# A two-layer decoder trunk on 8 cores: the triangular inverses of the delta rule solved to 16 rows by substitution and joined to 32 by products

## The chip, the cores and the metric

The kernel runs on all 8 cores of one Trainium2 chip. Every core runs the same program on its own tokens; nothing is exchanged between cores. The metric is the device time of the slowest core in microseconds (us). Engines: TensorE (PE in the profile, PEld is its weight load), VectorE (DVE), ScalarE (ACT), GpSimd (POOL), and SyncE (SP), which here only issues transfers.

## The reference, cut to what matters

Two layers over 1024 tokens of width 1024: layer 0 is a gated DeltaNet with 8 heads, layer 1 sliding-window attention. The change touches layer 0 alone:

```
q, k, v = conv + silu of x @ w_in, per head (128 wide)
lmat = where(strictly lower, (beta k) k^T * decay, 0)        # per head and chunk
uw   = triangular_solve(lmat, rhs, lower, unit_diagonal)     # (I + lmat)^-1 rhs
for n in chunks:                                             # a scan with a state
    v_new = u - w @ state
    o     = q_dec @ state + qk @ v_new
    state = state * exp(g_last) + k_dec^T @ v_new
y = (rmsnorm(o) * silu(z)) @ w_out ;  x = layernorm(alpha * x + y)
```

The kernel uses chunks of 128 tokens. So each head has 8 matrices of 128x128, lower triangular with ones on the diagonal, whose inverses are wanted.

## The kernel before

**Work of layer 0.** Each core projects up to 1024 tokens on q, k and v of 8 heads. Weights and activations are split in a high and a low part, so a product is three TensorE passes (`project`, L775: 128x512, for q 128x260). A slice of weights comes by DMA, ACT makes the high part (L538) and DVE the low part (L547). A projected tile goes PE, ACT (`evacuate`, L1139 and L1143), DVE (the convolution, `piece`, L1356), ACT (tanh, L1150), DVE (L1373). For each head h:

- `turn_keys` and `key_products` (L828, L836, PE), `decays` (L1193, ACT, which waits for the decay mask that POOL makes at L700), `matrices` (L1450, DVE) leave the 8 matrices in nT.
- SP moves the four 32x32 diagonal blocks of each matrix to DRAM (L645, `blocks_in`), and back to 128 partitions (L651, `blocks`), since GpSimd wants one small block per partition group.
- POOL inverts the 32 blocks of the head side by side by forward substitution: 31 steps m of a product (L730, rank) and an addition (L733, inverse). Each waits for the one before. After m = 3 comes the decay mask of head h+1 (`mask_decay`, L700), after the last step `scale_values` (L706), which waits for the turned values of head h.
- SP scatters the inverses to DRAM (L630, `blocks_out`) and on to the diagonal of xT (L637).
- `level` joins 32-blocks to 64 and then 128 rows on PE in four products (L869; L874 and L876; L880; L884), with copies on ACT (L1229, L1230, L1235) and DVE (L1504 to L1506, L1511) between them. Before the first, DVE transposes three blocks (kind "X", L1497 to L1499).
- The scan has 8 steps. One goes PE `with_state` (L895), DVE resid (L1519), PE `solve` (L909), ACT v_new (L1242), PE `update` (L923; L918 and L920 in the last two steps), DVE state (L1530). Even and odd heads have their own state, so two scans can run beside each other.

After the projections come the gate products Z (`gate_project`, L790) and, once the outputs of the heads are normalised and turned (`turn_outputs`, L936), the output product (`out_head`, L947, 16 calls of six matmuls). Layer 1 starts after its last one.

**What sets the order.** Each engine works its own queue in order and waits on semaphores. `plan()` runs at build time: `steps_of_first_layer()` lists every step with a cost, what it depends on and a queue, and the plan takes, again and again, the step that could start first, with the rank of its queue to break ties. It gives PE, ACT and DVE their orders (PE_PLAN, ACT_PLAN, DVE_PLAN). POOL and SP have orders written by hand: for each head SP does gather, load, then the scatter of the head before. TILE_ORDER gives the order of the 24 projected tiles.

## Time and profile before

| | us |
|---|---|
| median of 3 runs (lowest, highest) | 530.67 (529.9, 531.93) |
| the profiled execution | 530.58 |
| its span on the slowest core, number 5 | 528.7 |
| spans of the 8 cores | 514.7 to 528.7 |
| mean granted TensorE clock on core 5 | 0.932 of full |

Times in the rows are from the start of the span of core 5. Nine tenths of the span are in busy TensorE records, but a record at the half clock counts as busy for twice as long. An engine's idle time matters where TensorE's queue waits for it.

### The profile page before, as it was taken

To read this page: it belongs to the slowest core of one execution; us is meant where nothing else is said; L and a number is where in the kernel's file an instruction comes from. 1 tells how busy PE (TensorE), PEld (TensorE's weight loads), DVE (VectorE), ACT (ScalarE), POOL (GpSimd) and SP (SyncE) were. 2 spreads that over 40 slices of the span, in tenths; PEclk is the share of its full clock that TensorE was granted. 3 is DMA by queue.
4 is the path that set the end of the run, shared out by engine and by line. 5 is a ranking of instruction groups with operands and counts; after the bars stand their busy time and mean duration, and the time that the engine had idled before them with its cause. 6 is when DMAs were issued, how large, how long until landed. Compare 5 with 4: busy or idle time off the path is not lost.

```text
span 528.7 us, 9246 instructions; the slowest of 8 cores (514.7 to 528.7 us)
## 1 busy us (share of the span) xinstructions
PE 456.7 (86%) x3137; PEld 373.1 (71%) x3137; DVE 387.7 (73%) x759; ACT 258.6 (49%) x702; POOL 285.0 (54%) x610
## 2 busy tenths in 40 slices
PE   0899979998977899899999999989489876869983
PEld 0567868876966688778888887768378764657962
DVE  0677797868834786987898989896655548997864
ACT  1576646536614447357456466443423423746740
POOL 2001148878868588588388888788300012395810
PEclk9999989999997999999999999978759968998978
DMA  6724245361251440550641613734717335665411
GB/s 189 222 77 126 83 133 164 120 140 41 51 139 42 130 100 11 171 131 24 168 119 60 161 51 105 190 97 128 210 42 262 98 79 171 218 183 152 133 41 40
DMA packets 51358, 63.48 MB, mean 120 GB/s; under 512 B 30256, under 2 KB 35952, under 8 KB 51312
## 3 DMA queue, kind: packets, MB, share of 16 engines
q10 hardware_dynamic: 14880, 34.15, 21.2%
q1 hardware_dynamic: 36432, 28.75, 20.3%
q8 instruction: 25, 0.41, 0.3%
q14 instruction: 21, 0.17, 0.1%
HBM read 56.03 MB, written 6.85 MB: 119 GB/s over the span
## 4 chain that ended last, share of the span: by engine, by line
PE 46%; DVE 17%; POOL 12%; DMA 11%; ACT 6%; issue 5%; ACTq 1%; SPq 1%; DVEq 0%; POOLq 0%
PE ps L775 16%; POOL rank L730 6%; POOL inverse L733 5%; PE ps L947 4%; DMA v_tok<-in_xt 4%; DMA blocks<-blocks_in 3%; DVE conv L1356 3%; DVE w_lo L547 3%; PE ps L909 3%; PE ps L1097 3%; PE ps L923 2%; PE ps L895 2%; PE ps L790 2%; PE ps L991 2%; DMA w_raw<-in_wa 1%
## 5 line engine op out<-in xcount | busy, mean ns | idle before, releaser
L775 PE MATMUL ps<-act_hi,w_hi 128*128 128x512 f32 (+1 forms) x320 | 123.2, 385 | 7.3 <-DVE w_lo L547 3.7
L775 PE MATMUL ps<-act_hi,w_lo 128*128 128x512 f32 (+1 forms) x320 | 124.3, 388 | 0.0
L775 PE MATMUL ps<-act_lo,w_hi 128*128 128x512 f32 (+1 forms) x320 | 123.9, 387 | 0.0
L730 POOL TENSOR_TENSOR rank<-inverse,blocks 128x60 f32<-128x60 f32 (+24 forms) x248 | 97.3, 392 | 46.2 <-DMA blocks<-blocks_in 27.9
L733 POOL TENSOR_TENSOR inverse<-inverse,rank 128x60 f32<-128x60 f32 (+24 forms) x248 | 93.6, 377 | 19.4
L1356 DVE SCALAR_TENSOR_TENSOR conv<-xs,convw,conv 128x512 f32<-128x512 f32 (+1 forms) x120 | 89.0, 741 | 8.8 <-ACT xs L1143 6.5
L538 ACT ACTIVATE w_hi<-w_raw 128x512 fp32r<-128x512 f32 x132 | 76.3, 623 | 33.4 <-PE ps L775 10.2
L547 DVE TENSOR_TENSOR w_lo<-w_raw,w_hi 128x512 fp32r<-128x512 f32 x102 | 71.5, 728 | 13.4 <-ACT w_hi L538 13.0
L775 PEld LDWEIGHTS ps<-act_hi,w_hi 128*128 128x128 f32 x320 | 61.3, 192 | 16.9 <-DVE w_lo L547 4.7
L775 PEld LDWEIGHTS ps<-act_hi,w_lo 128*128 128x128 f32 x320 | 61.3, 192 | 7.8
L775 PEld LDWEIGHTS ps<-act_lo,w_hi 128*128 128x128 f32 x320 | 61.1, 191 | 8.1
L547 POOL TENSOR_TENSOR w_lo<-w_raw,w_hi 128x512 fp32r<-128x512 f32 x30 | 40.7, 1390 | 31.0 <-ACT w_hi L538 31.0
L1242 ACT ACTIVATE v_new<-ps,sc_cj 128x128 f32<-128x128 f32 x64 | 23.5, 367 | 64.2 <-PE ps L909 63.3
L1150 ACT ACTIVATE th<-conv 128x512 f32<-128x512 f32 (+1 forms) x40 | 23.4, 586 | 26.4 <-DVE conv L1356 25.0
L700 POOL TENSOR_SCALAR_AFFINE_SELECT decay<-decay 128x1024 f32<-128x1024 f32 x8 | 9.4, 1173 | 48.3 <-DMA decay<-gc_rows 47.3
L909 PE MATMUL ps<-resid,xT 128*128 128x128 f32 x112 | 25.7, 314 | 9.2 <-DVE resid L1519 9.0
L1519 DVE SCALAR_TENSOR_TENSOR resid<-ps,sc_nexp,v_tok 128x128 f32<-128x128 f32 x56 | 19.5, 347 | 18.4 <-PE ps L895 18.0
L1139 ACT ACTIVATE conv<-ps,convw 128x512 f32<-128x512 f32 (+1 forms) x40 | 25.5, 636 | 15.4 <-DVE kT L1373 5.7
L1530 DVE SCALAR_TENSOR_TENSOR state<-state,sc_elast,ps 128x128 f32<-128x128 f32 x48 | 16.5, 344 | 22.2 <-PE ps L923 21.7
L923 PE MATMUL ps<-v_new,k_dec 128*128 128x128 f32 x112 | 24.8, 307 | 9.0 <-ACT v_new L1242 9.0
L909 PEld LDWEIGHTS ps<-resid,xT 128*128 128x128 f32 x112 | 20.4, 204 | 16.2 <-DVE resid L1519 13.4
L923 PEld LDWEIGHTS ps<-v_new,k_dec 128*128 128x128 f32 x112 | 20.9, 207 | 13.7 <-ACT v_new L1242 11.0
(232 smaller groups left out, 930.2 us busy)
## 6 DMA issues: line engine op xcount, KB each, us to landing
w_raw<-in_w_tiles ACTq DMA_DIRECT2D x24, 512.0 KB, 3.8
w_raw<-in_wb SPq DMA_DIRECT2D x16, 512.0 KB, 4.6
blocks<-blocks_in SPq DMA_DIRECT2D x32, 128.0 KB, 3.1
v_turn<-v_tok ACTq DMA_DIRECT2D x8, 512.0 KB, 2.7
v_tok<-v_turn ACTq DMA_DIRECT2D x32, 128.0 KB, 3.3
w_raw<-in_wa ACTq DMA_DIRECT2D x8, 512.0 KB, 4.1
w_raw<-in_a_w_out ACTq DMA_DIRECT2D x8, 512.0 KB, 3.9
w_raw<-in_b_w_out SPq DMA_DIRECT2D x8, 512.0 KB, 3.7
```

The source lines that it names most:

```text
L538: act.activation(w_hi[ring_slot(n)][:, cut], w_raw[raw_slot(n)][:, cut], ACT.Copy).then_inc(S["s_whi"], 1)
L547: low = eng.tensor_tensor(w_lo[ring_slot(n)][:, cut], w_raw[raw_slot(n)][:, cut], w_hi[ring_slot(n)][:, cut].bitcast(F32), ALU.subtract)
L730: inner.next(pool.tensor_tensor(part, x[:, 0:rows, m:m + 1].broadcast_to([P, rows, w]), blocks[:, m:m + 1, m + 1:32].broadcast_to([P, rows ...
L733: last = pool.tensor_tensor(x[:, 0:rows, m + 1:32], x[:, 0:rows, m + 1:32], part, ALU.add)
L775: mm = pe.matmul(ps[:, g % 2, 0:WIDTH[g]], lhs[:, k * P:(k + 1) * P], rhs[:, k, cols], start=(i == 0), stop=(i == GROUP - 1))
L909: pe.matmul(scan.y.rearrange("p (a i) -> p a i", a=4), xT[h % 2][:, c, :], rhs, start=True, stop=True).then_inc(S["s_y" + scan.tail], 1)
L923: pe.matmul(scan.su, k_dec[h % KEY_RING][:, c, :], scan.v_new, start=True, stop=True)\
L947: mm = pe.matmul(ps[:, OUT_BANKS[t][half], :], (oT_hi, oT_lo)[part][:, h, t * P:(t + 1) * P], w, start=(h == 0 and i == 0), stop=(h == GH ...
L1139: act.activation(conv[b][:, :], ps[:, g % 2, CONV_K if kind == "q" else 0:WIDTH[g]], ACT.Copy, scale=convw[:, CONV_K - 1, tile:tile + 1])
L1150: act.activation(th[:, 0:conv[b].shape[1]], conv[b][:, :], ACT.Tanh).then_inc(S["s_th"], 1)
L1242: act.activation(scan.v_new, scan.y, ACT.Copy, scale=sc["cj"][:, h, b:b + 1])\
L1356: ins = dve.scalar_tensor_tensor(conv[b][:, :], xs[b][:, first:first + wide], convw[:, k, tile:tile + 1], conv[b][:, :], ALU.mult, ALU.add)
```

## The change

Substitution on POOL stops at diagonal blocks of 16 rows: 15 steps m in place of 31, over both 16-blocks of a 32-block at once (a dimension of 2 is added to the operands). The tile `inverse` holds these 16-blocks with zeros between them, as one compact tile of 128 partitions. It is reset from a blank copy in DRAM by a DMA, where POOL used memsets.

The 32-block that the next steps need is then made by two products on PE: `join_halves` 0 and 1, each 32 matmuls of 16 columns, with a transpose on DVE ahead (kind "T"), a copy on ACT between (u16) and a copy plus two transposes on DVE behind (kind "X"). This is done in `xc`, a compact tile with the 32 columns of each diagonal block. `level` 1 reads xc; xT gets its diagonal blocks from xc by four DMAs (`place_inverse`), for which `level` 3 waits. The loads and scatters are one DMA each where they were four. SP's order now comes from the plan (SP_PLAN). TILE_ORDER, the ranks of the queues and the costs in the plan are new.

```diff
-    "k0 k1 v0 q0 q1 v1 k2 q2 k3 v2 q3 v3 "
-    "k4 v4 k5 q4 v5 q5 k6 k7 v6 q6 q7 v7").split()]
+    "k0 k1 k2 q0 v0 q1 v1 v2 q2 k3 k4 q3 "
+    "v3 q4 k5 v4 v5 k6 k7 v6 q5 q6 v7 q7").split()]
...
-                for g in range(4):
-                    sp.dma_start(blocks[32 * g:32 * g + 32, :, :], blocks_in[h % 2]).then_inc(S["s_pb"], 16)
+                sp.dma_start(all_rows, blocks_in[h % 2].partition_broadcast(4)).then_inc(S["s_pb"], 16)
...
-                for g in range(4):
-                    sp.dma_start(blocks_out[h % 2][:, g:32:4, :], inverse[h % 2][32 * g:32 * g + 32, :, :]).then_inc(S["s_pout"], 16)
+                sp.dma_start(blocks_out[h % 2].rearrange("k (j g) i -> g k j i", g=4), solved_rows).then_inc(S["s_pout"], 16)
+            def gather_inverse(h):
+                sp.wait_ge(S["s_pout"], 16 * (h + 1))
+                if h:
+                    sp.wait_ge(S["s_lv"], 4 * (h - 1) + 2)
+                    sp.wait_ge(S["s_xt"], 64 * h)
+                sp.dma_start(xc[:, :, :], blocks_out[h % 2].rearrange("(c b) j i -> (b j) c i", b=4)).then_inc(S["s_xc"], 16)
+                if h + 1 < GH:
+                    sp.dma_start(solved_rows, blank).then_inc(S["s_xi"], 16)
...
-                for m in range(31):
-                    w, rows = 31 - m, m // 4 + 1
+                for m in range(15):
+                    w, rows = 15 - m, m // 4 + 1
...
+            def join_halves(h, i):
+                if i == 0:
+                    pe.wait_ge(S["s_bt"], h + 1)
+                    if h:
+                        pe.wait_ge(S["s_xl"], 2 * h)
+                else:
+                    pe.wait_ge(S["s_bu"], h + 1)
+                for c in range(NT):
+                    for b in range(4):
+                        rows = slice(32 * b, 32 * b + 32)
+                        if i == 0:
+                            mm = pe.matmul(ps[rows, LEVELS, 16 * c:16 * c + 16], nT[h % 2][32 * b:32 * b + 16, c, rows],
+                                           xr[32 * b:32 * b + 16, c, 0:16], start=True, stop=True)
+                        else:
+                            mm = pe.matmul(ps[rows, LEVELS, P + 16 * c:P + 16 * c + 16], u16[rows, c, :],
+                                           xc[rows, c, 16:32], start=True, stop=True)
+                mm.then_inc(S["s_bl"], 1)
...
+                elif kind == "T":
+                    dve.wait_ge(S["s_xc"], 16 * (h + 1))
...
+                    dve.transpose(xr[:, :, 0:32], xc[:, :, :]).then_inc(S["s_bt"], 1)
                 elif kind == "X":
...
-                    dve.transpose(xr[0:32, :, 0:32], x[0:32, :, 0:32])
-                    dve.transpose(xr[64:96, :, 0:32], x[64:96, :, 64:96]).then_inc(S["s_xr"], 1)
-                    dve.transpose(xr[32:64, :, 32:64], x[32:64, :, 32:64])
+                    dve.wait_ge(S["s_bl"], 2 * (h + 1))
+                    dve.tensor_copy(xc[:, :, 16:32], ps[:, LEVELS, P:2 * P].rearrange("p (c j) -> p c j", c=NT))\
+                       .then_inc(S["s_xb"], 1)
+                    dve.wait_ge(S["s_xb"], h + 1)
+                    dve.transpose(xr[:, :, 0:32], xc[:, :, :]).then_inc(S["s_xr"], 1)
+                    dve.transpose(xr[32:64, :, 32:64], xc[32:64, :, :])
```

**The place on PE of the first level of head 0.** Before, the first join of head 0 (`level` 0, L869) stands behind 302 wide matmuls of the projection and 72 of q:

```order
L775 MATMUL ps<-act_hi,w_hi 128x512
L775 MATMUL ps<-act_lo,w_hi 128x512
L869 MATMUL ps<-xr,nT 32x32 x16
L775 MATMUL ps<-act_hi,w_lo 128x512
L775 MATMUL ps<-act_hi,w_hi 128x512
L775 MATMUL ps<-act_lo,w_hi 128x512
```

In the change the two new products (L909, L912) stand behind 222 wide ones and 48 of q, with the products of the query of head 1 between them:

```order
L820 MATMUL ps<-act_hi,w_lo 128x512
L909 MATMUL ps<-xr,nT 32x16 x32
L890 MATMUL ps<-ident,qT 128x128 x2
L893 MATMUL ps<-qT,kT 128x128 x2
L820 MATMUL ps<-act_hi,w_hi 128x512
L820 MATMUL ps<-act_lo,w_hi 128x512
L912 MATMUL ps<-xc,u 32x16 x32
L820 MATMUL ps<-act_hi,w_lo 128x512
```

So the first join of the program has moved ahead of 80 wide matmuls and 24 of q.

**The stretch on PE between the last Z product and the first output product.** Before, 41 rows behind the last L790 and before the first L947; from the seventh of them on (a step of the scan of head 6, then the levels of head 7 begin between the next steps):

```order
L895 MATMUL ps<-state,kT 128x128
L909 MATMUL ps<-resid,xT 128x128
L923 MATMUL ps<-v_new,k_dec 128x128
L869 MATMUL ps<-xr,nT 32x32 x16
L895 MATMUL ps<-state,kT 128x128
L874 MATMUL ps<-xT,uT 32x32 x2
L876 MATMUL ps<-uT,xT 32x32
```

In the change this stretch has 13 rows, and holds only steps of the scans of heads 6 and 7 (L958, L972, L986 are what L895, L909, L923 were, L1010 is the output product):

```order
L972 MATMUL ps<-resid,xT 128x128
L981 MATMUL ps<-state,qT 128x128
L983 MATMUL ps<-v_new,aT 128x128
L986 MATMUL ps<-v_new,k_dec 128x128
L958 MATMUL ps<-state,kT 128x128
L972 MATMUL ps<-resid,xT 128x128
L986 MATMUL ps<-v_new,k_dec 128x128
L958 MATMUL ps<-state,kT 128x128
L999 MATMUL ps<-ident,o_all 128x128 x4
L972 MATMUL ps<-resid,xT 128x128
L986 MATMUL ps<-v_new,k_dec 128x128
L1010 MATMUL ps<-w_hi,oT_hi 128x512
```

The levels of head 7 and most of the scan of head 6 have moved up between the Z products, and under three steps of the scan of head 7 are left with nothing beside them.

**The transfers of SP.** Before (the first decays, gather and load of head 0, then gather and load of head 1 and the scatter and placing of head 0, and so on):

```order
L512 DMA decay<-gc_rows 128x1024
L645 DMA blocks_in<-nT 32x8x32 x4
L651 DMA blocks<-blocks_in 32x1024 x4
L645 DMA blocks_in<-nT 32x8x32 x4
L651 DMA blocks<-blocks_in 32x1024 x4
L630 DMA blocks_out<-inverse 256x1x32 x4
L637 DMA xT<-blocks_out 32x8x32 x4
```

In the change, in the middle of the program (gather of head 4, xc and blank for head 3, load of head 4, placing of head 3, scatter of head 4; the semaphores that SP waits for stand in brackets):

```order
L645 DMA blocks_in<-nT 32x8x32 [waits s_m]
L645 DMA blocks_in<-nT 32x8x32 x3
L666 DMA xc<-blocks_out 128x8x32 [waits s_xt,s_lv,s_pout]
L668 DMA inverse<-blank 128x256
L653 DMA blocks<-blocks_in 128x1x1024 [waits s_inv,s_pin]
L678 DMA xT<-xc 32x8x32 [waits s_y1,s_xb]
L678 DMA xT<-xc 32x8x32 x3
L658 DMA blocks_out<-inverse 4x256x32 [waits s_inv]
```

The load is one transfer of 512 KB whose source is 4 times the same 128 KB (`partition_broadcast(4)`), the scatter one whose target has 4 as its first dimension, and one more trip (xc) stands between inverse and join.

## Rows read from the trace of the kernel before

**Rows 1.** The page, parts 1 and 2: busy time; 40 slices of 13.2 us.
```profile
PE 456.7 (86%) x3137; PEld 373.1 (71%) x3137; DVE 387.7 (73%) x759; ACT 258.6 (49%) x702; POOL 285.0 (54%) x610
PEclk9999989999997999999999999978759968998978
```
**Rows 2.** Windows: stretch, length, busy us (xinstructions) by engine, TensorE clock, DMA share, GB/s.
```profile
core 5: us, PE busy (x) PEld busy (x) DVE busy (x) ACT busy (x) POOL busy (x), PEclk, DMA share, GB/s
71.20:74.80 3.60, 0.04 (x1) 0.04 (x1) 3.56 (x7) 0.42 (x1) 2.63 (x7) 0.92 0.22 90
155.80:161.50 5.70, 0.06 (x1) 0.00 (x0) 1.30 (x3) 2.73 (x11) 4.58 (x15) 0.83 0.16 24
159.60:166.40 6.80, 4.88 (x38) 3.65 (x40) 2.91 (x6) 4.05 (x12) 5.54 (x17) 0.50 0.00 0
...
346.10:349.20 3.10, 1.32 (x7) 0.88 (x6) 3.10 (x7) 2.31 (x5) 2.63 (x7) 1.00 0.11 13
...
350.70:360.90 10.20, 10.15 (x94) 7.84 (x96) 6.95 (x13) 4.19 (x10) 8.69 (x20) 0.50 0.32 106
367.40:378.00 10.60, 7.40 (x38) 5.68 (x37) 9.46 (x21) 5.00 (x12) 2.87 (x11) 1.00 0.76 225
378.00:398.50 20.50, 15.55 (x150) 12.42 (x150) 9.95 (x28) 5.01 (x13) 4.49 (x3) 0.50 0.27 77
...
422.40:432.60 10.20, 8.15 (x25) 6.29 (x26) 4.51 (x15) 1.92 (x7) 1.77 (x2) 0.50 0.41 103
```
**Rows 3.** POOL in time: start, us, line, operands, [idle before <-releaser].
```profile
146.17 0.54 POOL L733 TENSOR_TENSOR inverse<-inverse,rank 128x8 f32<-128x8 f32 x1
...
155.04 0.24 POOL L730 TENSOR_TENSOR rank<-inverse,blocks 128x31 f32<-128x31 f32 x1 [3.48 <-DMA blocks<-blocks_in]
...
157.65 1.09 POOL L700 TENSOR_SCALAR_AFFINE_SELECT decay<-decay 128x1024 f32<-128x1024 f32 x1
```
**Rows 4.** ACT in time, at 159 us.
```profile
158.77 1.86 ACT L1193 ACTIVATE decay<-decay,sc_ngc 128x128 f32<-128x128 f32 x6 [7.26 <-POOL decay L700]
...
161.12 0.35 ACT L1242 ACTIVATE v_new<-ps,sc_cj 128x128 f32<-128x128 f32 x1
```
**Rows 5.** ACT in time: v_new in two steps of one scan, nothing beside them on PE.
```profile
373.66 0.37 ACT L1242 ACTIVATE v_new<-ps,sc_cj 128x128 f32<-128x128 f32 x1
...
377.42 0.37 ACT L1242 ACTIVATE v_new<-ps,sc_cj 128x128 f32<-128x128 f32 x1 [0.23 <-PE ps L909]
```
**Rows 6.** PE in time: level 0 of head 0; first and next after level 1 of head 3.
```profile
120.44 0.39 PE L775 MATMUL ps<-act_hi,w_hi 128*128 128x512 f32 x1
120.66 0.39 PE L775 MATMUL ps<-act_lo,w_hi 128*128 128x512 f32 x1
120.98 0.69 PE L869 MATMUL ps<-xr,nT 32*32 32x32 f32 x32
121.60 0.50 PE L775 MATMUL ps<-act_hi,w_lo 128*128 128x512 f32 x1
...
244.17 0.22 PE L874 MATMUL ps<-xT,uT 32*32 32x32 f32 x2
...
244.80 0.39 PE L775 MATMUL ps<-act_hi,w_hi 128*128 128x260 f32 x1
```
**Rows 7.** Who waited for whom: PE at the levels, whole span.
```profile
PE ps L874 <- ACT uT L1230: 1.0, 1, 1.0
...
PE ps L880 <- DVE xT L1506: 0.5, 1, 0.5
...
PE ps L869 <- DVE xr L1498: 0.3, 1, 0.3
...
PE ps L884 <- ACT uT L1235: 0.2, 1, 0.2
```
**Rows 8.** SP in time: gather and load of head 0, then its scatter and placing.
```profile
63.03 1.80 SPq L645 DMA_DIRECT2D blocks_in<-nT  x4
67.63 1.70 SPq L651 DMA_DIRECT2D blocks<-blocks_in  x4
...
107.04 2.57 SPq L630 DMA_DIRECT2D blocks_out<-inverse  x4
115.77 1.80 SPq L637 DMA_DIRECT2D xT<-blocks_out  x4
```
**Rows 9.** POOL in time: first and last of the 62 operations of head 0's inverse.
```profile
71.70 0.42 POOL L730 TENSOR_TENSOR rank<-inverse,blocks 128x31 f32<-128x31 f32 x1 [16.20 <-DMA blocks<-blocks_in]
...
75.33 1.35 POOL L700 TENSOR_SCALAR_AFFINE_SELECT decay<-decay 128x1024 f32<-128x1024 f32 x1
...
104.52 0.69 POOL L733 TENSOR_TENSOR inverse<-inverse,rank 128x8 f32<-128x8 f32 x1
```
**Rows 10.** Transfers: line, count, size, median us from issue to landing.
```profile
blocks_out<-inverse SPq DMA_DIRECT2D x32, 32.0 KB, 3.1
xT<-blocks_out SPq DMA_DIRECT2D x32, 32.0 KB, 2.5
```
**Rows 11.** Transfers of SP's queue, 67.6:71.7: packets, MB, share of 16 engines.
```profile
q1 hardware_dynamic: 192, 0.52, 44.6%
```
**Rows 12.** The same for 186.5:190.8.
```profile
q1 hardware_dynamic: 1254, 0.55, 55.7%
```

More of the change, by code:

```diff
@@ L116 @@
 FIRST = 3
-START, LATENCY, FETCH = 31.0, (0.1, 0.31), 4.5
+START, LATENCY = 31.0, (0.1, 0.31)
+LANDING = {"fetch": 4.5, "decays": 4.8, "vout": 4.0, "vin": 4.0, "gather": 3.7, "load": 2.6, "scatter": 2.6, "inverse": 2.5, "place": 2.2, "L": 0.35, "B": 0.35}
 def steps_of_first_layer():
@@ L199, in steps_of_first_layer @@
             add("act", "decays", ("decays", h + 1, 0), 0.1, ("dve", "KK", h, 1))
[L200 to L203 removed]
+        add("sp", "into", ("gather", h, 0), 1.8, ("dve", "KK", h, 1))
+        add("sp", "into", ("load", h, 0), 0.5, ("sp", "gather", h, 0), h and ("pool", "inv", h - 1, 1))
@@ L283, in plan @@
                 continue
-            ready = max([free.get(key[0], START)] + [ends[d] + (FETCH if d[1] in ("fetch", "decays", "vout", "vin") else LATENCY[key[0] == "pe"]) for d in after])
+            ready = max([free.get(key[0], START)] + [ends[d] + LATENCY[key[0] == "pe"] + (LANDING.get(d[1], 0) if d[0] != "dve" and (d[0], d[1][0]) not in (("act", "L"), ("act", "B")) else 0) for d in after])
             if best is None or (round(ready, 3), rank) < best[0]:
@@ L693, in _ @@
                 steps.next(pool.memset(xT[q // 2][:, 4 * (q % 2):4 * (q % 2) + 4, :], 0.0))
+            steps.next(pool.memset(inverse[:, :], 0.0))
+            steps.wait()
+            for g in range(4):
+                steps.next(pool.memset(inverse[32 * g:32 * g + 32, g:256:36], 1.0))
+            steps.wait()
+            steps.next(pool.memset(u16[:, :, 16:32], 0.0))
+            steps.wait()
+            for b in range(4):
+                steps.next(pool.tensor_copy(u16[32 * b:32 * b + 32, :, 16:32], ident[32 * b:32 * b + 32, 32 * b + 16:32 * b + 32]
+                                            .unsqueeze(1).broadcast_to([32, NT, 16])))
+            steps.wait()
             inner = Link(pool, S["s_pool"])
@@ L710, in _ @@
             mask_decay(0)
+            inner.wait()
             for h in range(GH):
[L713 to L721 removed]
                 pool.wait_ge(S["s_ak"], h + 1)
```

145 lines of the change are left out of this document (85 added, 60 removed).

## The prediction

> **What bounds the kernel now.** I read the page first: TensorE's records fill 86% of the span, and POOL, which inverts the blocks, only 54% [rows 1]. So the first answer is that a shorter inverse hides. The second reading is of windows, for what TensorE loses. It loses time in two ways: it waits, or it works at the half clock of 1.2 GHz, where a busy microsecond is worth half. Four places in layer 0 stand out [rows 2]. At 155.8 it waits 5.6 of 5.7 us, and its 4.9 busy us up to 166.4 are at half clock. At 346.1 it waits 1.8 of 3.1 us, and the 10.15 busy us from 350.7 are at half clock. From 367.4 to 398.5 it is busy 22.95 of 31.1 us, 15.55 of them at half clock. At 422.4 there is one more half-clock stretch.
>
> The third reading is of the queues at 156 us, to see whose fault it is. POOL ends the inverse of head 1 at 146.7, gets the blocks of head 2 only at 155.0, and the decay mask stands four steps further on, at 157.65 [rows 3]. ACT waits 7.26 us for that mask, and the v_new of the scan stands behind it in ACT's queue, so the scan stops, and TensorE with it [rows 4]. That is POOL's lateness reaching TensorE through two queues.
>
> **The change part by part**, against the profiled execution's own 530.6 us (the median of the runs shown is 530.67, the same).
>
> *POOL.* 30 operations in place of 62 for each head. The inverse of head 0 takes 71.70 to 105.21, with a mask of 1.35 inside [rows 9]: 32.2/62 = 0.52 us for each operation and the gap behind it. 30 of them and the mask are 16.9 us, 16.6 less than before. POOL does 8 heads, so some 130 us leave it, but they lie beside TensorE. What counts is where TensorE stood waiting.
>
> *The stop at 156 us.* POOL is past head 1 well before and the mask no longer waits. Gained: 5.6 of waiting and 4.88/2 = 2.4 of slow clock, 8.0.
>
> *346 to 361 us.* Here the scan of head 5 runs beside too few Z products. In the new order it lies among projections. Gained 1.8 + 10.15/2 = 6.9.
>
> *367 to 398 us.* The work done is worth 7.40 + 15.55/2 = 15.2 us of 31.1, so 15.9 are lost. Between the last Z and the first output product the order had 41 rows, now 13: under three steps of head 7's scan remain bare. A bare step takes 377.42 - 373.66 = 3.76 us [rows 5], and I take 1.1 of it as products (16 of them fill some 6.0 of the 7.40 busy us, the last Z aside). What stays is 2.7 x 2.66 = 7.2, and I leave 3 for a slow clock behind it. Gained 15.9 - 10.2 = 5.7.
>
> *The end of layer 0.* The half clock at 422.4 costs 8.15/2 = 4.1, and 2.0 are waits [rows 2]. The last head's scan, normalising and turning still end the layer, so I count 3.5 of the 6.1. The four gains are 24.1 us.
>
> *The products.* 16 new calls on TensorE, each 32 matmuls of 16 columns, two records each. Level 0 of head 0 (16 matmuls, 32 records) moves the next product from 120.98 to 121.60: 0.62 us. Level 1 (24 matmuls, 48 records, same tiles of 32) takes 244.17 to 244.80: 0.63 [rows 6]. So three matmuls in a group cost what two do. A call of 64 records is between 0.62 and 64/48 x 0.63 = 0.84 if groups of four behave alike, and 1.24 at worst at level 0's rate. I take 0.75, near the closer row: 16 x 0.75 = 12.0 us, all on the path, as TensorE is full there. (Ends 9.9 and 19.8.)
>
> That row also stands against a rule. The Trainium skill (TensorE: Matmul & The Clock Gate, "Back-to-back issue gap") gives matmuls of up to 64 columns a floor of about 25 ns from one to the next. By it, as an estimate, a call would be 64 x 25 ns = 1.6 us, the 16 calls 25.6, and the forecast 13.6 us higher. The measured 13 ns for a record here speaks against the floor, and the sum goes by the measurement.
>
> *Handing over.* 32 levels cost TensorE 2.0 us of waits [rows 7], as the plan fills them. 16 more calls: +1.0. DVE gets a transpose over 128 partitions and a copy for each head, under 1 us beside a queue with 73% of its time busy [rows 1]; ACT a small copy. Both beside. If their queues were late, the price is that of the rival below. SP's blank transfer and the third trip (xc) are in the chain of the next point; behind a late xc wait the next load and the next gather, and the placing waits only for level 3, three handovers later.
>
> *Head 0's inverse comes too late for its new place.* TensorE reaches the first new product 80 wide matmuls and 24 of q sooner. A wide one is 0.23 us (120.44 to 120.66 [rows 6]), q half of it: 21.3 us. Without the wait of 3.6 at 71.2 [rows 2], which belonged to a weight slice of the old order, that is 120.98 - 21.3 - 3.6 = 96.1. The chain starts where it did: gather at 63.03, load at 67.63 [rows 8]. With one issue instead of four the blocks land at about 71, the inverse ends at 87.9. The scatter took 8.7 us here (107.04 to 115.77, 1.9 of it later issues) and 3.1 in the median, the next trip 2.5 [rows 8, 10], a transpose 0.4: ready at 94 to 98.5, if the merged transfers spread over 16 engines as the old ones did. They may not: their first dimension is 4, and no transfer in the trace has one under 32. If four engines carry them: the load's window has 0.446 x 16 x 4.1 = 29 engine-us [rows 11], 1.8 over 16 engines and 7.3 over 4, so +5.5. The scatter's 1024 packets of 128 B are some 13 ns each (55.7% of 16 x 4.3 us = 38, less 102 packets of 4 KB at 0.23, over 1152 [rows 12]): 0.8 over 16, 3.3 over 4, +2.5. Ready then at 102 to 106.5. So TensorE waits between 0 and 10 us, and as no row decides, I take the middle, 5.5.
>
> **Sum:** 530.6 + 12.0 - 24.1 + 1.0 + 5.5 = **525.0 us**.
>
> **The rivals.**
>
> *All handed over in time (516).* Head 0 is in time (-5.5) and the bare steps leave no slow clock (-3). For it: levels wait only 2.0 us now [rows 7]. Against: the chain of head 0 is within 2 us of its place at best.
>
> *Narrow transfers (536), slower.* The transfers run on four engines and every head's inverse is 8 us later. It decides where the order leaves under some 38 us of TensorE work between a head's key products and its join. By the order, heads 3 and 6 have 35 us, the others 43 to 58. Head 0 costs 10 instead of 5.5 (+4.5), heads 3 and 6 some 2.5 each (+5), and the clock falls behind a wait as it did at 159.6, +1: 525.0 + 10.5 = 535.5. What speaks for it in the rows is the 4 in front of both shapes; against it that the trace has no such transfer.
> The Trainium skill (DMA: Bandwidth & Descriptors, "Why a DMA increments its semaphore by 16 and not by 1") states that the outermost dimensions of both sides set how many engines a transfer gets, the largest number up to 16 that divides both; here that is 4. No run so far shows it.
>
> *Queues hold each other (543), slower.* DVE and ACT wait in order for T, B and X. Where a wait for xc comes too early in DVE's queue, convolutions and state updates stand behind it, as v_new stood behind the decays. At 2.3 us for each of 8 heads this is +18. It decides where DVE has no slack to catch up; its 73% speak against it.
>
> *It does nothing.* If no wait of TensorE was POOL's, the products alone would give 543; the queues at 156 us speak against that for one place at least.
>
> **How the numbers follow.** Forecast 0.42; all in time 0.17; narrow 0.26; queues or nothing gained 0.15. About 0.5% (2.7 us) is what a measurement of this kernel can tell from no change: faster is under 528.0, slower over 533.3. Around 525 the unsure terms (products -2 to +8, head 0 -5.5 to +4.5, gains +/-4) put 0.32 of the 0.42 under 528.0 and 0.09 within. With 0.17 and 0.04 of the narrow case: faster 0.53. Same: 0.09, 0.07 of narrow, 0.01: 0.17. Slower: 0.30. The range takes the first two cases and narrow with its own spread, and leaves the ends of the last: 512 to 541.
>
> **What would show it.** Right: no ACT wait near 7 us for L749's mask; the new calls at 0.6 to 0.85 us each from start to the next product; 30 operations of POOL in some 16 us for head 0; under 9 us of waits between the last Z and the first output product; TensorE waiting a few us before the first new call near 96 us. Narrow is right if load and scatter land in over 6 and 5 us and the waits before the calls of heads 0, 3 and 6 hold the loss. The forecast is wrong in its base if waits and slow clock in layer 0 do not shrink by about 24 us, or if a call costs over 1 us.

## The result, and the profile after

The changed kernel takes **556.0 us** (median of 4 runs, 551.53 to 558.15), the kernel before 531.3 in the same comparison: a ratio of 1.0478 with a 95% interval of 1.0425 to 1.0531, slower. The forecast was 525.0, its range ended at 541. The profiled execution took 558.02 us, its slowest core (2) has a span of 556.3. Some executions of a kernel are slow ones, with the cores of one die at a lower clock, so every time of a run below is the median of its other executions, and every ratio is made without the slow ones.

The page of the kernel after, parts 1, 2 and 4, in the layout of [rows 1]; slices of 13.9 us, and the last two rows are the chain of work that ended last, by engine and by line:

```profile
PE 462.2 (83%) x4161; PEld 378.9 (68%) x4161; DVE 380.5 (68%) x767; ACT 259.4 (47%) x710; POOL 175.9 (32%) x324
PE   0999979399795999999899799499597697977983
PEclk9999998699798799999999899699799799899988
PE 32%; DMA 32%; POOL 13%; DVE 12%; issue 5%; ACT 3%; SPq 2%; ACTq 1%; DVEq 0%; POOLq 0%
```

POOL did what was asked of it: 175.9 us in 324 instructions for 285.0 in 610. But TensorE's row now has dips in which it does nothing, and a third of the chain is transfers. Who waited for whom on TensorE, the same view as [rows 7], then on DVE and ACT (us in total, times, longest):

```profile
PE ps L909 <- DVE xr L1567: 37.4, 7, 8.7
PE ps L972 <- DVE resid L1596: 5.6, 4, 4.3
...
DVE xr L1567 <- DMA xc<-blocks_out: 42.3, 7, 10.2
```

L909 is the first join product, L1567 the transpose T ahead of it, and T waits for the trip back, xc. Seven of eight heads wait there; in [rows 7] no head waited over 1.0 us for a level. Behind several of these waits TensorE works at the half clock of 1.2 GHz: so it does from 106.9 on, behind the 8.7 us of head 0. Windows of the kernel after, columns as in [rows 2]:

```profile
98.20:106.90 8.70, 0.06 (x1) 0.00 (x0) 0.46 (x2) 0.00 (x0) 0.00 (x0) 0.72 0.60 149
106.90:110.00 3.10, 3.06 (x72) 2.62 (x72) 3.03 (x5) 0.77 (x5) 1.06 (x1) 0.50 0.27 78
155.80:161.50 5.70, 5.70 (x107) 4.49 (x102) 3.14 (x8) 4.33 (x15) 4.61 (x15) 1.00 0.09 16
194.00:199.00 5.00, 5.00 (x40) 4.04 (x41) 3.48 (x8) 3.44 (x14) 0.00 (x0) 1.00 0.26 80
346.10:361.40 15.30, 7.39 (x150) 5.73 (x149) 4.78 (x13) 1.59 (x5) 0.00 (x0) 0.67 0.55 134
424.10:437.00 12.90, 9.30 (x39) 6.91 (x38) 10.03 (x25) 5.29 (x13) 0.00 (x0) 0.74 0.74 172
437.00:474.20 37.20, 28.27 (x133) 22.94 (x131) 23.74 (x50) 15.19 (x32) 1.39 (x2) 0.91 0.62 192
```

The stop at 156 us is gone (5.70 busy of 5.70, for 0.06). At 346 us, where 6.9 us were to be won, the join of head 6 waits instead.

Now the transfers. SP in time for head 0, to be read beside [rows 8], with the load of head 3, which has nothing in its way, and POOL's first steps behind those two loads:

```profile
64.43 0.66 SPq L653 DMA_DIRECT2D blocks<-blocks_in  x1
...
88.48 0.56 SPq L658 DMA_DIRECT2D blocks_out<-inverse  x1
89.16 2.17 SPq L653 DMA_DIRECT2D blocks<-blocks_in  x1
93.19 0.38 SPq L666 DMA_DIRECT2D xc<-blocks_out  x1
...
191.26 0.56 SPq L653 DMA_DIRECT2D blocks<-blocks_in  x1
```

```profile
75.50 0.53 POOL L775 TENSOR_TENSOR rank<-inverse,blocks 128x30 f32<-128x30 f32 x1 [23.03 <-DMA blocks<-blocks_in]
...
87.74 0.72 POOL L778 TENSOR_TENSOR inverse<-inverse,rank 128x8 f32<-128x8 f32 x1
...
201.28 0.42 POOL L775 TENSOR_TENSOR rank<-inverse,blocks 128x30 f32<-128x30 f32 x1 [11.22 <-DMA blocks<-blocks_in]
```

The load of head 0 takes 11.1 us until POOL works with it (64.43 to 75.50), that of head 3 takes 10.0, where it took 4.1 before (67.63 to 71.70, [rows 8, 9]). The inverse itself takes 13.0. The scatter takes 4.7 (88.48, and xc is issued at 93.19). In the stretch 194 to 199 only that load of head 3 moves:

```profile
q1 hardware_dynamic: 98, 0.40, 25.7%
```

98 packets of 4 KB keep 25.7% of 16 engines busy, that is 4.1 engines: four work all the time and twelve rest. Such a transfer is called narrow below, and one that uses all 16 wide. A packet is 0.257 x 16 x 5.0 / 98 = 0.21 us, and the 32 packets of each of the four engines 6.7 us. The Trainium skill's rule on how many engines a transfer gets (DMA: Bandwidth & Descriptors, "Why a DMA increments its semaphore by 16 and not by 1") said four here, and the trace agrees.

And the row that neither the forecast nor its rival had: what stood behind the load of head 1 (89.16) on those four engines. Transfers issued in 93 to 103, size, and us from issue to landing:

```profile
v_turn<-v_tok ACTq DMA_DIRECT2D x1, 512.0 KB, 10.7
w_raw<-in_w_tiles ACTq DMA_DIRECT2D x1, 512.0 KB, 8.8
xc<-blocks_out SPq DMA_DIRECT2D x1, 128.0 KB, 13.2
inverse<-blank SPq DMA_DIRECT2D x1, 128.0 KB, 13.9
```

The medians of the eight xc and v_turn, from the page:

```profile
v_turn<-v_tok ACTq DMA_DIRECT2D x8, 512.0 KB, 5.6
...
xc<-blocks_out SPq DMA_DIRECT2D x8, 128.0 KB, 2.9
```

This xc took 13.2, and the wait of 8.7 at the join of head 0 is that. The trace also has the time at which each of the 16 engines was done with its part of a transfer, and there the four engines can be seen. For xc, twelve parts land at 96.3 to 97.7 and the last four at 105.1 to 106.4. The load ahead of it lands on its four engines at 103.4 to 104.3, 15.1 us after its issue. A transfer of another queue (v_turn, issued by ACT at 93.75) was held as well: twelve parts at 97.2 to 98.5, four at 103.0 to 104.5. In a3 below, where the load is wide, the 16 parts of xc all land within 3.1 us (94.1 to 97.2).

The held v_turn reaches POOL too. It is the first leg of the values of head 0, for which the scaling waits, and the inverse of head 1 stands behind that scaling and begins only at 113.04:

```profile
108.94 2.07 POOL L755 TENSOR_TENSOR v_tok<-v_tok,sc_rk 128x1024 f32<-128x1024 f32 x1 [20.49 <-DMA v_tok<-v_turn]
```

### The profile page after: what moved, and what is told of

Same layout as the page of the kernel before. It is cut to its first block, busy times and chain, and to the rows that moved or that the text cites. A ratio compares the mean times of both kernels' runs of the same rounds, so it can differ in the third digit from the quotient of the medians.

```text
span 556.3 us, 11015 instructions; the slowest of 8 cores (541.0 to 556.3 us)
## 1 busy us (share of the span) xinstructions
PE 462.2 (83%) x4161; PEld 378.9 (68%) x4161; DVE 380.5 (68%) x767; ACT 259.4 (47%) x710; POOL 175.9 (32%) x324
## 4 chain that ended last, share of the span: by engine, by line
PE 32%; DMA 32%; POOL 13%; DVE 12%; issue 5%; ACT 3%; SPq 2%; ACTq 1%; DVEq 0%; POOLq 0%
PE ps L820 10%; DMA blocks_out<-inverse 8%; DMA blocks<-blocks_in 7%; DMA xc<-blocks_out 7%; POOL rank L775 6%; POOL inverse L778 6%; PE ps L1010 3%; PE ps L835 3%; PE ps L1162 2%; DMA w_raw<-in_a_w_out 2%; DMA state<-in_wa 2%; PE ps L804 2%; DMA blocks_in<-nT 2%; DVE w_lo L560 2%; DMA v_turn<-v_tok 2%
## 5 line engine op out<-in xcount | busy, mean ns | idle before, releaser
L820 PE MATMUL ps<-act_hi,w_lo 128*128 128x512 f32 (+1 forms) x320 | 126.4, 395 | 0.7 <-issue 0.7
L820 PE MATMUL ps<-act_hi,w_hi 128*128 128x512 f32 (+1 forms) x320 | 125.7, 393 | 0.0
L560 DVE TENSOR_TENSOR w_lo<-w_raw,w_hi 128x512 fp32r<-128x512 f32 x102 | 67.4, 689 | 15.9 <-ACT w_hi L551 15.8
L775 POOL TENSOR_TENSOR rank<-inverse,blocks 128x24 f32<-128x24 f32 (+10 forms) x120 | 43.7, 364 | 79.1 <-DMA blocks<-blocks_in 70.9
L755 POOL TENSOR_TENSOR v_tok<-v_tok,sc_rk 128x1024 f32<-128x1024 f32 x8 | 15.9, 1983 | 131.4 <-DMA v_tok<-v_turn 131.4
L1313 ACT ACTIVATE v_new<-ps,sc_ssk 128x128 f32<-128x128 f32 x64 | 23.0, 365 | 54.3 <-PE ps L972 54.2
L778 POOL TENSOR_TENSOR inverse<-inverse,rank 128x24 f32<-128x24 f32 (+10 forms) x120 | 42.8, 357 | 9.4
L909 PE MATMUL ps<-xr,nT 16*32 16x16 f32 x512 | 7.4, 199 | 37.4 <-DVE xr L1567 37.4
L909 PEld LDWEIGHTS ps<-xr,nT 16*32 16x32 f32 x512 | 6.6, 133 | 40.3 <-DVE xr L1567 40.1
L1567 DVE STREAM_TRANSPOSE xr<-xc 128x256 f32<-128x256 f32 x8 | 3.5, 440 | 42.3 <-DMA xc<-blocks_out 42.3
L1607 DVE SCALAR_TENSOR_TENSOR state<-state,sc_elast,ps 128x128 f32<-128x128 f32 x48 | 16.5, 343 | 17.6 <-PE ps L986 17.5
L972 PE MATMUL ps<-resid,xT 128*128 128x128 f32 x112 | 23.7, 297 | 5.6 <-DVE resid L1596 5.6
```

Source lines behind the costliest of these rows:

```text
L560: low = eng.tensor_tensor(w_lo[ring_slot(n)][:, cut], w_raw[raw_slot(n)][:, cut], w_hi[ring_slot(n)][:, cut].bitcast(F32), ALU.subtract)
L775: inner.next(pool.tensor_tensor(part, solved[:, :, 0:rows, m:m + 1].broadcast_to([P, 2, rows, w]), near[:, :, m:m + 1, m + 1:16].broadcast ...
L778: last = pool.tensor_tensor(solved[:, :, 0:rows, m + 1:16], solved[:, :, 0:rows, m + 1:16], part, ALU.add)
L820: mm = pe.matmul(ps[:, g % 2, 0:WIDTH[g]], lhs[:, k * P:(k + 1) * P], rhs[:, k, cols], start=(i == 0), stop=(i == GROUP - 1))
L972: pe.matmul(scan.y.rearrange("p (a i) -> p a i", a=4), xT[h % 2][:, c, :], rhs, start=True, stop=True).then_inc(S["s_y" + scan.tail], 1)
L1313: act.activation(scan.v_new, scan.y, ACT.Copy, scale=sc["cj"][:, h, b:b + 1])\
```

## The experiments

The theory (N): the load, now one transfer with a first dimension of 4, is the loss, by its length and by holding four engines. Rivals: the new order puts the joins too early (O); products and handovers cost it (P). "Both in four" below is the changed kernel with load and scatter issued as four transfers each; the c, d, e and p runs and g1 are edits of it, f1, g2 and g3 edits of the change itself. The kernel before ran at 528.9 beside the a and b runs, 530.0 beside c, d and p1, 528.5 beside e, f and p2, 528.3 beside g.

**a1_load_four**, load alone in four.

```diff
-                sp.dma_start(all_rows, blocks_in[h % 2].partition_broadcast(4)).then_inc(S["s_pb"], 16)
+                for g in range(4):
+                    sp.dma_start(all_rows[32 * g:32 * g + 32, :, :], blocks_in[h % 2]).then_inc(S["s_pb"], 16)
-                pool.wait_ge(S["s_pb"], 16 * (h + 1))
+                pool.wait_ge(S["s_pb"], 64 * (h + 1))
```

> The changed kernel with its load of the blocks issued as four transfers of 32 rows each, as before the change, and nothing else. In the trace of the change the one load of head 0 takes 11.0 us from its issue at 64.4 to 75.4 and that of head 2 10.2; the scatter takes 4.7 to 9.9. Theory N (the narrow load is the loss, and it holds four of the 16 engines, on which the next trip then stands): the load lands in some 4 us, xc of head 0 is complete near 98 us in place of 106.4, and TensorE's waits before the first join product, 37.4 us, fall under 18; with the slow clock behind them that is 556 - 20 - 5 = 531 us. Rival O (the new order puts the joins too early, whatever the transfers do): the waits stay over 25 us, 546. Rival P (products and handovers cost it): 552 to 556.

Measured 524.4 us (two executions, 523.9 and 524.9), beside 528.9 of before and 556.0 of the change. This one line takes off all of the 31 us that the change was over the forecast. Who waited for whom, then SP's issue and POOL's first step for head 3:

```profile
PE ps L910 <- DVE xr L1568: 22.8, 6, 7.3
```

```profile
176.04 1.99 SPq L654 DMA_DIRECT2D blocks<-blocks_in  x4
```

```profile
180.73 0.24 POOL L776 TENSOR_TENSOR rank<-inverse,blocks 128x30 f32<-128x30 f32 x1 [2.23 <-DMA blocks<-blocks_in]
```

4.7 us for 10.0. The loss went, as theory N said, and by 7 us more than its 531. The waits stayed higher than it said (22.8, not under 18). And xc of head 0 still took 8.6: a wide load ahead of it delays it too, though less.

**a2_scatter_four**, scatter alone in four.

```diff
-                sp.dma_start(blocks_out[h % 2].rearrange("k (j g) i -> g k j i", g=4), solved_rows).then_inc(S["s_pout"], 16)
+                for g in range(4):
+                    sp.dma_start(blocks_out[h % 2][:, g:32:4, :], solved_rows[32 * g:32 * g + 32, :, :]).then_inc(S["s_pout"], 16)
-                sp.wait_ge(S["s_pout"], 16 * (h + 1))
+                sp.wait_ge(S["s_pout"], 64 * (h + 1))
```

> The changed kernel with its scatter of the inverse issued as four transfers of 32 rows each, as before the change, and nothing else. Theory N with the loss in the load: one scatter takes 4.7 us where nothing stands in its way, four issues of 0.6 and a landing of 3.1 are 4.9, so no gain, 554 to 558. If the narrow scatter is a loss of its own (as the prediction had it, 2.5 us for each head), 556 - 8 = 548. Rivals O and P: 554 to 558.

Measured 552.6, ratio to before 1.0433 (1.0341 to 1.0525), for 1.0478 of the change: no gain that can be told, though the interval is too wide to rule out a few us. That four issues eat what the narrow scatter costs is how the expectation had it (4.9 us for 4.7); a1 beside a3 below says the same, 524.4 in both.

**a3_both_four**, both edits.

> Both: load and scatter as four transfers each. Theory N: as the load alone or up to 3 us less, 528 to 532, waits before the first join product under 18 us. Rival O: 545, waits over 25 us. Rival P: 552 to 556, with TensorE's waits gone but its work and the handovers in their place. Had all of the loss been in the two transfers, the time would be that of the forecast with head 0 in time, 520.

Measured 524.4, ratio 0.9928 (0.9886 to 0.9970): 0.7% faster than before, 4 us under what theory N expected, and within 0.6 us of the forecast. The waits before the joins are 21.8 us all the same, and not under 18:

```profile
PE ps L911 <- DVE xr L1569: 21.8, 6, 7.1
```

**b1_before_one**, the kernel before with its load and scatter merged as the change merges them.

```diff
-                for g in range(4):
-                    sp.dma_start(blocks[32 * g:32 * g + 32, :, :], blocks_in[h % 2]).then_inc(S["s_pb"], 16)
+                sp.dma_start(blocks[:, :, :], blocks_in[h % 2].partition_broadcast(4)).then_inc(S["s_pb"], 16)
...
-                    sp.dma_start(blocks_out[h % 2][:, g:32:4, :], inverse[h % 2][32 * g:32 * g + 32, :, :]).then_inc(S["s_pout"], 16)
+                sp.dma_start(blocks_out[h % 2].rearrange("k (j g) i -> g k j i", g=4), inverse[h % 2][:, :, :]).then_inc(S["s_pout"], 16)
```

> The kernel before with its load and its scatter each merged into one transfer, as the change does it, and nothing else. Theory N: each load lands some 6 us later (11 in place of 4 to 5), and since POOL's inverse waits for it and fills 33 of the 38 us of a head, nearly all of it adds up over seven heads: 530.7 + 20 to 40 = 551 to 571. Rivals O and P: the transfers cost at most 1 us more for each head and the fewer issues give some of it back: 528 to 536.

Measured 568.9, ratio 1.0743 (1.0678 to 1.0808): +39 us by the ratio, without any of the rest. Who waited, on TensorE and in SP's queue, and SP in time:

```profile
PE ps L867 <- DVE xr L1496: 21.3, 3, 8.2
...
SPq L636 <- DMA blocks_out<-inverse: 111.3, 8, 17.8
```

```profile
110.16 0.54 SPq L649 DMA_DIRECT2D blocks<-blocks_in  x1
110.74 0.55 SPq L629 DMA_DIRECT2D blocks_out<-inverse  x1
123.38 1.79 SPq L636 DMA_DIRECT2D xT<-blocks_out  x4
```

The scatter is issued 0.6 us behind a load and is there 12.6 us later, where one with nothing ahead took 4.7. The four parts of the load land at 119.5 to 120.5 and those of the scatter behind them, at 122.2 to 123.4: the two narrow transfers stood in one line.

The Trainium skill (DMA: Bandwidth & Descriptors, "Why a DMA increments its semaphore by 16 and not by 1") says that a transfer of such a queue over fewer than 16 engines takes the lowest-numbered ones. By that, narrow transfers always meet; the 12.6 us agree.

**c1_old_order**: both in four, with the order of tiles and the planner's ranks of before (the ranks are not shown), and the wait of the trip back as shown.

```diff
-    "k0 k1 k2 q0 v0 q1 v1 v2 q2 k3 k4 q3 "
-    "v3 q4 k5 v4 v5 k6 k7 v6 q5 q6 v7 q7").split()]
+    "k0 k1 v0 q0 q1 v1 k2 q2 k3 v2 q3 v3 "
+    "k4 v4 k5 q4 v5 q5 k6 k7 v6 q6 q7 v7").split()]
...
-                    sp.wait_ge(S["s_lv"], 4 * (h - 1) + 2)
+                    sp.wait_ge(S["s_xd"], h)
```

> Load and scatter as four transfers each, and the order of the weight tiles and the planner's ranks as before the change; the trip back waits for DVE's copy instead of the product ahead of it. Theory: the gains of the prediction at 346 to 361 us (6.9) and 367 to 398 us (5.7) belong to the new order and are lost here, while the joins stand later and TensorE waits for them less (up to 10 us of the 21.8): 524.4 + 12.6 - 8 = 529, with three bare steps or more of head 7's scan at the end. Rival: the new order is worth nothing, what helps is POOL's shorter inverse: 520 to 525.

Measured 531.3, ratio 1.0034 (1.0003 to 1.0066), 5.6 us over both in four as ratios. The new order is worth about that in all, about as the expected time had it. It is what is left of a gain and a loss: c1 waits before the joins only 4.2 us, where both in four waits 21.8. So the run doesn't say that the 12.6 us counted for the two places were too many.

**p1_products_twice** and **p2_first_twice**: both in four, and the 32 products of each new call (p1), or of the first call of each head only (p2, `range(2 - i)` in place of `range(2)`), made twice.

```diff
-                for c in range(NT):
+                for c in [c for c in range(NT) for _ in range(2)]:
```

> Load and scatter as four transfers each, and each of the 16 new calls makes its 32 products twice over. A call of 64 records takes 0.65 us at full clock and 0.99 at half. Theory: the products are all on the path, as the prediction counted them: 524.4 + 16 x 0.65 to 0.75 = 535 to 536. Rival: at the heads where TensorE waits the chain is longer than its work, and only part shows: 524.4 + 3 to 6 = 527 to 530. If a call costs the 25 ns a record that a rule would have, 524.4 + 25.6 = 550.

> Load and scatter as four transfers each, and only the first of the two new calls of each head makes its 32 products twice. With both doubled the first calls ran 128 records at 8.5 ns, and the second ones stood up to 4.8 us on issue inside, 8.9 us in all, so that 16 calls cost 17.3 us more. Theory: without that stall a call costs 0.55 to 0.85 us and all of it is on the path: 8 of them 524.4 + 4.4 to 7 = 529 to 531. Rival: hidden behind the chain of the heads, 524 to 527. If a call costs over 1 us (as 17.3/16 says), 533 or more.

Measured 542.6 (ratio 1.0254, 1.0222 to 1.0287) and 537.3 (two executions, 535.8 and 538.8, beside 528.5). Against both in four that is 17.3 us more by the ratios and 13 by the times, 1.1 and 1.6 for a doubled call, far over what the calls take in the trace. TensorE of p1, then of p2, in time:

```profile
206.42 1.26 PE L911 MATMUL ps<-xr,nT 16*32 16x16 f32 x128
208.96 0.24 PE L914 MATMUL ps<-xc,u 32*32 32x16 f32 x4
210.28 1.23 PE L914 MATMUL ps<-xc,u 32*32 32x16 f32 x124 [1.08 <-issue]
```

```profile
257.93 0.64 PE L914 MATMUL ps<-xc,u 32*32 32x16 f32 x55
261.09 0.34 PE L914 MATMUL ps<-xc,u 32*32 32x16 f32 x9 [2.52 <-issue]
```

In p2 the second call is as it was, 64 records, and stops for 2.52 us inside, released by nothing that the profile shows. Such stops come to 8.9 us before this line in p1 (six of them) and to 3.8 in p2 (two). Both in four has none, but g1 below, in which nothing is doubled, has one:

```profile
285.74 0.69 PE L914 MATMUL ps<-xc,u 32*32 32x16 f32 x60
289.02 0.24 PE L914 MATMUL ps<-xc,u 32*32 32x16 f32 x4 [2.58 <-issue]
```

So the doubled runs have more stops, but doubling is not what it takes for one, and what causes them is open. The doubling is no clean price either: the stops hold 8.9 of the 17.3 us in p1 and 3.8 of the 13 in p2, and p2 fits neither theory. I take the price of a call from the trace alone, and what a call costs on the path is not shown by a run.

**d0_scale_later**: both in four; POOL scales the values of head h-1 inside the inverse of head h, not ahead of it. The cause to be tested, in the run with both in four, POOL in time:

```profile
331.15 2.20 POOL L757 TENSOR_TENSOR v_tok<-v_tok,sc_rk 128x1024 f32<-128x1024 f32 x1 [19.63 <-DMA v_tok<-v_turn]
333.31 2.09 POOL L766 TENSOR_TENSOR sc_rk<-sc_rk,powers 128x8 f32<-128x8 f32 x1
335.37 0.24 POOL L777 TENSOR_TENSOR rank<-inverse,blocks 128x30 f32<-128x30 f32 x1
```

```diff
                     if m == 3 and h + 1 < GH:
                         mask_decay(h + 1)
-                scale_values(h)
+                    if m == 7 and h:
+                        scale_values(h - 1)
+            scale_values(GH - 1)
```

> Load and scatter as four transfers each, and POOL scales the values of head h-1 not before the inverse of head h but behind its eighth step; the order of the other engines is untouched. In the run with both in four, POOL stands 19.6 us before the scaling of head 6 (until 331.15) while the blocks of head 7 have been there since 321.1, and starts that inverse at 335.4; TensorE then waits 6.6 us before the join of head 7 and works 7.9 us at half clock. Theory Q (POOL's queue holds the inverse for a value that the inverse does not need): the inverse of head 7 ends near 338.5 in place of 348.8, the 6.6 us and 4 us of slow clock go: 524.4 - 10 = 514. Rival R (another thing is late right behind, as the scan of head 6 or the place of head 7 in the order): 521 to 525. If the scaling is now late for the scans: slower than 526.

Measured 530.8, ratio 1.0024 (0.9976 to 1.0072): some 5 us slower than without it by the ratios. Theory Q fell: what came is the last case of the expectation, the scaling late for the scans. POOL, then TensorE, in this run:

```profile
189.56 2.10 POOL L757 TENSOR_TENSOR v_tok<-v_tok,sc_rk 128x1024 f32<-128x1024 f32 x1
```

```profile
191.77 0.77 PE L976 MATMUL ps<-v_tok,xT 128*128 128x128 f32 x2 [2.69 <-issue]
```

The scan of head 2 begins when the scaling ends (191.66), and TensorE stood 2.69 us ahead of it. The profile names no releaser there; that it was the scaling is read from the two times. So the later scaling took from the scans what it was to give to the inverse.

**d2_scale_costs** and **g1_costs_alone**: both in four, and the planner is given what the transfers measured; d2 with the edit of d0, g1 without.

```diff
-LANDING = {"fetch": 4.5, "decays": 4.8, "vout": 4.0, "vin": 4.0, "gather": 3.7, "load": 2.6, "scatter": 2.6, "inverse": 2.5, "place": 2.2, "L": 0.35, "B": 0.35}
+LANDING = {"fetch": 4.5, "decays": 4.8, "vout": 4.0, "vin": 4.0, "gather": 3.7, "load": 2.2, "scatter": 2.2, "inverse": 3.5, "place": 2.6, "L": 0.35, "B": 0.35}
...
-        add("sp", "into", ("load", h, 0), 0.5, ("sp", "gather", h, 0), h and ("pool", "inv", h - 1, 1))
-        add("sp", "out", ("scatter", h, 0), 0.6, ("pool", "inv", h, 1))
+        add("sp", "into", ("load", h, 0), 2.4, ("sp", "gather", h, 0), h and ("pool", "inv", h - 1, 1))
+        add("sp", "out", ("scatter", h, 0), 2.4, ("pool", "inv", h, 1))
```

The power goes from 1.8 to 2.1 and a join call from 0.55 to 0.65; in d2 the planner also has the scaling in its new place.

> As the run before, and the planner is told of it and of what the transfers measured: load and scatter 2.4 us of issuing and 2.2 to land (0.5 and 0.6, and 2.6), the trip back 3.5 (2.5), the placing 2.6 (2.2), the power 2.1 (1.8), a join call 0.65 (0.55). Theory Q with an order too early for the chain: TensorE's waits before the first join products, 21.8 us for six heads, fall under 10, and the time comes to 508 to 514. Rival R: the waits stay about as they are since the two long ones are at head 0, where nothing else is there to do, and head 7: 519 to 525.

> Load and scatter as four transfers each, and the planner has the measured costs, with the load at its old rank ahead of the trip back. Of the two edits of the best kernel (516.0) this is the costs alone; the place of the load alone gave 535.6, both transfers in four alone 524.4. Theory C (the order was made for a chain that is too short, and the costs mend that): 514 to 520. Rival D (it takes both: a load ahead of the trip back lengthens it, and the costs tell the planner nothing of that): 522 to 528.

d2: 524.6, ratio 0.9900 (0.9861 to 0.9940). g1: **518.4**, ratio 0.9838 (0.9771 to 0.9905). The costs gain some 5 us on both in four (g1), theory C, with intervals that overlap a little, and 6.6 us on d0 (d2), with intervals apart. The later scaling costs 3 us by the ratios and 6 by the times (d2 beside g1), but there the intervals overlap. TensorE's waits before the joins in g1:

```profile
PE ps L911 <- DVE xr L1569: 2.3, 1, 2.3
```

2.3 for 21.8: theory O was right for a second, smaller part. But 19.5 us less of these waits gave only some 5 us of time, so the waits before the joins are a sign of the loss and not its price.

**f1_narrow_behind**, **e1_load_behind**, **e2_behind_costs**, **g2_narrow_costs**, **g3_narrow_behind_costs**: narrow as in the change (f1, g2, g3) or both in four (e1, e2); the load of head h+1 behind the trip back of head h on SP's queue (f1, e1, e2, g3); the planner told of the transfers (e2 as g1; g2 and g3 load 9.5, scatter 4.1; g2 and g3 with the wait of c1).

```diff
-        add("sp", "into", ("load", h, 0), 0.5, ("sp", "gather", h, 0), h and ("pool", "inv", h - 1, 1))
+        add("sp", "into", ("load", h, 0), 0.5, ("sp", "gather", h, 0), h and ("sp", "inverse", h - 1, 0))
```

> The changed kernel with its narrow transfers, and in the planner the load of head h+1 comes behind the trip back of head h on SP's queue, not ahead of it. In the trace of the change that trip takes 13.2 us for head 0, with the load of head 1 ahead of it. Theory B (the narrow load costs twice, by its own 10 us and by holding four engines for what stands behind it): head 0's trip takes under 5 us, the wait before its join, 8.7, goes, and 556 becomes 546. Rival L (only the load's own length counts): the later load makes the inverses of the next heads later by as much as it waits, 556 to 562.

> Load and scatter as four transfers each, and the load of head h+1 behind the trip back of head h. With the load ahead, that trip of head 0 took 7.8 us (89.4 to 97.2) where the median is some 3, and POOL can't begin the next inverse before the trip back and the blank that follows it anyway. Theory B: head 0's trip takes 3 to 4 us, and the 7.1 us of waiting at 90.6 with the slow clock behind it shrink by 4 and 2: 524.4 - 6 = 518. Rival L: the planner, which gives the load another place, moves the joins too: 522 to 530.

> As the run before, and the planner has the measured costs of the transfers, the power and the join calls. If the order is what still holds it, the waits before the first join products fall under 10 us and the time to 512 to 517. Rival: as with the costs alone, the waits go from the joins into the scans: 521 to 527.

> The changed kernel with its narrow transfers, and a planner that knows them: load 9.5 us to land (2.6), scatter 4.1 (2.6), the trip back 3.5 (2.5), the placing 2.6 (2.2), the power 2.1, a join call 0.65; the trip back waits for DVE's copy instead of the product ahead of it. Theory C in its strong form (the loss is an order that does not know the length of its transfers): TensorE's waits before the joins fall from 37.4 to under 15 and the time from 556 to 530 to 535. Rival N (the chain itself is too long, since it is serial from head to head through POOL and one set of buffers): 545 to 556.

> As the run before, and the narrow load of head h+1 behind the trip back of head h. Theory N with the four engines as a cost of its own: the trip back is not held and it gains up to 5 us on the run before. If only the load's length counts, which now begins later for every head: 5 us or more slower than the run before.

| run | transfers | load behind xc | planner told | us | ratio (95%) |
|---|---|---|---|---|---|
| the change | narrow | no | no | 556.0 | 1.0478 (1.0425 to 1.0531) |
| f1 | narrow | yes | no | 555.3 | 1.0466 (1.0363 to 1.0568) |
| g2 | narrow | no | yes | 559.0 | 1.0606 (1.0527 to 1.0686) |
| g3 | narrow | yes | yes | 538.2 (two) | 1.0286 (1.0166 to 1.0406) |
| a3 | four | no | no | 524.4 | 0.9928 (0.9886 to 0.9970) |
| e1 | four | yes | no | 535.6 | 1.0128 (1.0082 to 1.0174) |
| g1 | four | no | yes | 518.4 | 0.9838 (0.9771 to 0.9905) |
| e2 | four | yes | yes | **511.4** (two) | 0.9640 (0.9525 to 0.9755) |

"(two)" marks a median of two executions only. The two edits don't add. With the planner told, a load behind the trip back gains 17 us by the ratios and 21 by the times where it is narrow, and 7 to 10 where it is in four. The trip of head 0 in g2, then in g3, and TensorE's first join row in each:

```profile
xc<-blocks_out SPq DMA_DIRECT2D x1, 128.0 KB, 13.0
```

```profile
xc<-blocks_out SPq DMA_DIRECT2D x1, 128.0 KB, 3.8
```

```profile
109.75 1.05 PE L909 MATMUL ps<-xr,nT 16*32 16x16 f32 x64 [9.72 <-DVE xr L1567]
```

```profile
100.51 0.73 PE L909 MATMUL ps<-xr,nT 16*32 16x16 f32 x64 [1.05 <-DVE xr L1567]
```

In four the same trip of head 0 took 7.7 with the load ahead of it (g1) and 3.3 with the load behind (e2). So any load ahead holds the trip, by some 4 us here, and a narrow one by some 9: about 5 us more for the four engines, and at the join of head 0 the wait goes from 9.72 to 1.05. How much of the 17 to 21 us of the whole kernel is the four engines' part is not shown, as the wide load gains from its new place too. With the planner not told, the same edit gains nothing (f1) or loses 11 us (e1): theory B's times failed, though the waits before the joins fell (to 17.8 and 9.8 us in all). The other waits of those traces, for v_new (13.2 in f1), hold a part; what the planner's other order costs there in full is not settled. And g2 says that with the load ahead of the trip back the planner's knowing the lengths is of no use: it is no faster than the change. g1 and e2 beat both kernels. e2 looks the better: its interval ends at 0.9755 and that of g1 begins at 0.9771, but it rests on two executions. It does so with more waits before the joins (9.4 us) than g1 has (2.3).

## Why the prediction was wrong, point by point

*POOL off the path.* Right. 30 operations and the mask take 13.0 us for head 0, under the 16.9 counted, and the window at 156 us is full.

*The gains, 24.1.* At 156 the wait and the slow clock are gone from the window, for which 8.0 were counted. The 6.9 at 346 did not in the change: 7.39 busy of 15.30 us at a clock of 0.67, behind the join of head 6. Between the last Z and the first output product TensorE waits 3.6 of 12.9 us (424.1 to 437.0) at a mean clock of 0.74: under 9, as marked, and the 5.7 may have come. The end of the layer kept its holes (28.27 busy of 37.20). With wide transfers the order was worth some 5.6 us by c1, where 12.6 were counted, but that is with 17.6 us more of waits before the joins set against it. Each gain alone is not shown.

*The products, +12.0.* The size of a call was right by the trace; that all 16 are on the path, as the sum had it, no run shows. The kernel after, first new call of head 3 and the next product:

```profile
222.49 0.73 PE L909 MATMUL ps<-xr,nT 16*32 16x16 f32 x64 [1.13 <-DVE xr L1567]
223.14 0.49 PE L958 MATMUL ps<-state,kT 128*128 128x128 f32 x2
```

0.65 us, and 0.99 where the clock is halved, as for head 0. 0.65 / 64 is 10 ns for a record, and 20 ns for each of the 32 matmuls. The Trainium skill's floor of about 25 ns from one matmul to the next (TensorE: Matmul & The Clock Gate, "Back-to-back issue gap") would make it, as an estimate, 1.6 us taken for records and 0.8 us for matmuls; the measurement decides, and is under both.

*Head 0's inverse, +5.5: the step that failed.* The text bounded the narrow case, found no row to decide it, and took the middle between four and sixteen engines. There is no middle: the transfers are narrow, at every head. The term was 5.5 us at head 0 alone; the trace has 8.7 us of waits there and 28.7 more at six other heads, and issuing the load in four took 31 us off the time (a1). The row asked for as evidence against ("the trace has no such transfer") was no evidence, and the shape was in the diff.

*The narrow rival, 536, was the right mechanism and 20 us too small.* Its terms, one by one. The load's 5.5 us was near: 10.0 to 11.1 for 4.1 is 6 to 7. The scatter's 2.5 was nothing that a2 can tell. Missing was what stands behind a narrow transfer on its four engines: 13.2 us for a trip of 2.9, and with it the inverse's blank and, by way of v_turn, POOL's next inverse. And the slack was counted by rows of TensorE's order from key products to join, which gave heads 0, 3 and 6; seven waited, 37.4 us in all, with the slow clock behind them. Those three hold 17.7 of the 37.4, head 3 only 1.1. A head's load also waits for the inverse of the head ahead of it and for its place on SP, so lateness is handed on, which b1 shows by itself (+39 us with nothing changed but the two transfers).

*Queues hold each other, 543.* Not the cause here: the transfers in four took 29 us off (by the ratios) with no queue changed. But d0 shows such a mechanism at POOL.

*The total, once the transfers are wide.* Both in four came to 524.4 beside the forecast of 525.0, and that is luck in part. Its waits before the joins are 21.8 us, where the forecast had 5.5 for head 0 and 1.0 for handing over. So other terms of the sum were off by about as much the other way, and no run shows which.

*The marks named.* No wait of ACT near 7 us for the mask: the longest is 5.6 (7.3 before), but the sum has not shrunk, 10.2 us in two waits for 10.0 in two. Calls in 0.6 to 0.85: right at full clock. A wait near 96 us: 8.7 us from 98.2. Narrow, if the load takes over 6 us and the scatter over 5, and heads 0, 3 and 6 hold the loss: load yes, scatter 4.7 with nothing ahead of it, and the three heads hold half. The mark on the base, 24 us less of waits and slow clock in layer 0, can't be read from the change, where the waits at the joins stand on top.

## What to carry to other kernels

Look at the first dimension of both sides of a transfer before merging several into one: four issues of 0.4 to 0.7 us each that run on sixteen engines beat one that runs on four, and the narrow one also holds those four for whatever is queued behind it. A mechanism that the diff's shapes already decide is not to be split down the middle. When an order comes from a planner, change its costs and its order together and measure the pair: one edit gained nothing or 17 us depending on the other, and with the transfers in four it lost 11 or gained 7 to 10.
